# Threshold updates on GpSimd, even counts on ScalarE, and other durations in the plan of a hybrid attention layer

**Trace summary.** One profiled execution on the slowest core, in us unless ns is written; L12 is line 12 of the kernel. 1 busy time (PEld: TensorE's weight loads), 2 busy tenths in 40 slices (PEclk: granted clock), 3 DMA queues, 4 the chain that ended last, 5 costly groups with the idle time before them and its releaser, 6 DMA issues.

```text
span 1340.5 us, 27735 instructions; the slowest of 8 cores (1333.8 to 1340.5 us)
## 1 busy us (share of the span) xinstructions
PE 981.5 (73%) x7908; PEld 530.0 (40%) x7908; DVE 910.9 (68%) x2200; ACT 972.4 (73%) x1720; POOL 318.5 (24%) x768
## 2 busy tenths in 40 slices
PE   3066640089998978888789788788878888877775
PEld 3032220067775534444344344344444444433332
DVE  1545677733334677788888888888887888887531
ACT  2044757655555667768789789899989899897774
POOL 2374210044441132322222222212121112111100
PEclk9586555599999988889899899999999999999999
DMA  8833120087742120110110110101010001000000
GB/s 229 264 104 102 52 57 0 0 248 218 203 133 71 43 68 9 56 56 23 34 56 20 37 51 7 56 2 56 1 51 7 35 22 51 6 1 17 1 17 16
DMA packets 61715, 83.09 MB, mean 62 GB/s; under 512 B 19200, under 2 KB 39424, under 8 KB 61568
## 3 DMA queue, kind: packets, MB, share of 16 engines
q1 hardware_dynamic: 61568, 81.33, 19.9%
HBM read 68.15 MB, written 13.09 MB: 61 GB/s over the span
## 4 chain that ended last, share of the span: by engine, by line
PE 51%; ACT 18%; issue 13%; DVE 10%; DMA 3%; SPq 2%; POOL 1%; ACTq 0%; DVEq 0%; POOLq 0%
PE psx L786 9%; ACT sb_mb L1659 6%; ACT sb_P L1667 5%; PE psx L880 4%; PE psx L1029 4%; PE psx L982 3%; PE psx L984 3%; PE psx L972 3%; ACT sb_rr L1645 3%; PE psx L1036 3%; PE psx L973 3%; PE psx L901 3%; DMA sb_cf<-w_in 3%; DVE sb_sc L1327 2%; PE psx L1007 2%
## 5 line engine op out<-in xcount | busy, mean ns | idle before, releaser
L1667 ACT ACTIVATE sb_P<-psx 128x512 bf16<-128x512 f32 x676 | 418.0, 625 | 115.1 <-PE psx L958 58.6
L1388 DVE TENSOR_SCALAR_CACHE_REDUCE sb_mb<-sb_sc,sb_bis 128x1664 bf16<-128x1664 f32 (+13 forms) x159 | 243.6, 1533 | 73.7 <-POOL sb_bis L1781 70.7
L1645 ACT ACTIVATE sb_rr<-psx,sb_wabs 128x512 f32<-128x512 f32 (+4 forms) x376 | 251.6, 680 | 34.2 <-PE psx L910 16.1
L1327 DVE SCALAR_TENSOR_TENSOR sb_sc<-sb_rr,sb_wsgn,sb_sc 128x512 f32<-128x512 f32 (+4 forms) x329 | 227.6, 692 | 31.7 <-ACT sb_rr L1645 16.3
L1659 ACT ACTIVATE sb_mb<-sb_sc,sb_bis 128x2464 bf16<-128x2464 f32 (+14 forms) x145 | 212.7, 1467 | 44.0 <-DVE sb_bis L1407 34.5
L786 PE MATMUL psx<-sb_w_in_b,sb_hT 128*128 128x512 bf16 (+2 forms) x800 | 184.4, 377 | 15.4 <-DVE sb_sga L1232 3.6
L1029 PE MATMUL psx<-sb_KA_ckv,sb_P 128*128 128x129 bf16 x1088 | 105.9, 222 | 43.4 <-ACT sb_P L1667 39.6
L901 PE MATMUL psx<-sb_KT,sb_qiT 128*128 128x512 bf16 (+3 forms) x304 | 108.5, 359 | 21.9 <-ACT sb_rr L1645 17.1
L1029 PEld LDWEIGHTS psx<-sb_KA_ckv,sb_P 128*128 128x128 bf16 x1088 | 74.1, 98 | 116.6 <-issue 95.7
L786 PEld LDWEIGHTS psx<-sb_w_in_b,sb_hT 128*128 128x128 bf16 x800 | 77.0, 101 | 99.4 <-issue 37.8
L982 PE MATMUL psx<-sb_qbT,sb_KT 128*128 128x512 bf16 x272 | 107.2, 394 | 9.3 <-DVE sb_mb L1417 5.5
(11 more groups left out here) (236 smaller groups left out, 1852.7 us busy)
## 6 DMA issues: line engine op xcount, KB each, us to landing
sb_xb<-xp SPq DMA_DIRECT2D x32, 512.0 KB, 3.6
y_p<-sb_xb SPq DMA_DIRECT2D x16, 512.0 KB, 2.6
sb_sc<-w_in SPq DMA_DIRECT2D x12, 512.0 KB, 7.6
sb_cf<-c_kidx SPq DMA_DIRECT2D x32, 128.0 KB, 3.2
sb_cf<-c_ckv SPq DMA_DIRECT2D x16, 256.0 KB, 3.2
sb_cf<-c_k SPq DMA_DIRECT2D x16, 256.0 KB, 4.0
sb_cf<-c_v SPq DMA_DIRECT2D x16, 256.0 KB, 5.1
sb_sc<-c_ckv SPq DMA_DIRECT2D x16, 256.0 KB, 3.0
```

The source lines that it names most:

```text
L1327: e.scalar_tensor_tensor(out=dst, in0=rr[no % NRR][:, 0:n], scalar=wsgn[:, h:h + 1], in1=dst, op0=ALU.mult, op1=ALU.add).then_inc(sig("dve ...
L1388: e.tensor_scalar(out=t["mb"][:, 0:nd], in0=t["sc"][:, 0:nd], scalar1=bis[:, 0:1], scalar2=None, op0=ALU.is_ge, op1=ALU.add, accum_out=bis ...
L1645: e.activation(out=rr[no % NRR][:, 0:n], in_=w_bank("dot", key)[:, 0:n], func=AF.Relu, scale=wabs[:, h:h + 1]).then_inc(sig("act_idx", "rr ...
L1667: e.activation(out=Pt[no % 3][0:f["nk"], :], in_=bank(no % 2)[0:f["nk"], :], func=AF.Exp).then_inc(sig("act_att", "P", no), 1)
```

**Starting point.**

- median of 3 runs: 1341.51 us (1339.04 to 1410.52)
- profiled execution: 1342.08 us
- its span, slowest core (7): 1340.5 us
- spans of the 8 cores: 1333.8 to 1340.5 us
- granted TensorE clock, mean of a core: 0.892 to 0.896
- busy TensorE / ScalarE / VectorE / GpSimd: 981.5 / 972.4 / 910.9 / 318.5 us
- chain that ended last: TensorE 51%, ScalarE 18%, issue 13%, VectorE 10%

**Computes.**

```python
def dsa_attend(k, v, k_idx, pos_k, rel_bias, n_top, q, q_idx, w_idx, pos_q):
    dots = jnp.einsum('bthd,bsd->bths', q_idx, k_idx).astype(jnp.float32) * (IDX_DIM ** -0.5)
    score = jnp.einsum('bths,bth->bts', jax.nn.relu(dots), w_idx.astype(jnp.float32))
    score = jnp.where(chunk_admissible(pos_q, pos_k)[None], score, -jnp.inf)
    _, sel = lax.top_k(score, n_top)          # n_top = 256
    ...
    logits = jnp.einsum('btkgd,btjkd->btkgj', qg, k_sel).astype(jnp.float32) * (B_HEAD_DIM ** -0.5) + bias
    p = jax.nn.softmax(logits, axis=-1).astype(v.dtype)
    o = jnp.einsum('btkgj,btjkd->btkgd', p, v_sel)
```

**Patch.** In the prompt's tiles the even halvings are now counted on ScalarE and the odd ones on VectorE (before: even on VectorE, odd on ScalarE), so that ScalarE counts 10 of 19 in place of 9. Every threshold of a prompt tile is worked out on GpSimd, also behind a VectorE count. The planner's durations and its TensorE rate are other numbers, and so the orders of all engines may differ.

```diff
-PE_RATE = 2100.0
+PE_RATE = 2390.0
...
     def counters(it, i):
 
-        return ("ACT", "DVE") if i == S else ("ACT",) if it % 2 else ("DVE",)
+        return ("ACT", "DVE") if i == S else ("DVE",) if it % 2 else ("ACT",)
 
     def updater(it, i):
 
-        return "POOL" if counters(it, i) == ("ACT",) else "DVE"
+        return "DVE" if i == S else "POOL"
...
-            e = {"x0": {"ACT": 1.3}, "x1": {"DVE": 0.3, "POOL": 0.9}, "x2": {"DVE": 0.8}, "hT": {"ACT": 1.1}, "g0a": {"ACT": 1.1},
+            e = {"x0": {"ACT": 1.04}, "x1": {"DVE": 0.15, "POOL": 0.65}, "x2": {"DVE": 0.66}, "hT": {"ACT": 0.9}, "g0a": {"ACT": 0.62},
...
         if k == "R":
-            return {"ACT": 0.14 + width(s_[1:]) / 1100.0}
+            return {"ACT": 0.145 + width(s_[1:]) / 1200.0}
         if k == "A":
-            return {"DVE": 0.22 + width(s_[1:]) / 960.0}
+            return {"DVE": (0.13 if s_[3] else -0.1) + width(s_[1:]) / 960.0 if width(s_[1:]) > 256 else 0.4}
...
-            return {"ACT": 0.4 + n / 1200.0} if counters(*s_[1:]) == ("ACT",) else {"DVE": 0.2 + n / 960.0}
+            return {"ACT": 0.28 + n / 1200.0} if counters(*s_[1:]) == ("ACT",) else {"DVE": 0.13 + n / 957.0}
...
             return {"PE": 512.0 * ((2 if u[1] == "m" else 1) + (1 if f["mask"] else 0) + (1 if f["bias"] is not None else 0)) / PE_RATE,
-                    "ACT": 0.57}
+                    "ACT": 0.48}
         if k == "pv":
-            return {"PE": (516 if s_[2] == "m" else 400) / PE_RATE}
+            return {"PE": 0.222 if s_[2] == "m" else 0.12}
         if k == "bu":
-            return {"DVE": 0.9 if s_[2] == S else 0.65} if updater(*s_[1:]) == "DVE" else {"POOL": 0.9}
+            return {"DVE": 0.93 if s_[2] == S else 0.62} if updater(*s_[1:]) == "DVE" else {"POOL": 0.75}
...
         if k == "mask":
-            return [("DVE", ("bu", NITER - 1, s_[1]))]
+            return [(updater(NITER - 1, s_[1]), ("bu", NITER - 1, s_[1]))]
...
-        po.wait_ge(*at("sgn", i, it))
-        e.tensor_scalar(out=bis[:, 7:8], in0=bis[:, 4:5], scalar1=n - 2.0 * TOPK + 1.0, scalar2=wid[:, 0, it:it + 1], op0=ALU.is_le,
-                        op1=ALU.mult).then_inc(sig("pool_bis", "d", i, it), 1)
+        if counters(it, i) == ("ACT",):
+            po.wait_ge(*at("sgn", i, it))
+            e.tensor_scalar(out=bis[:, 7:8], in0=bis[:, 4:5], scalar1=n - 2.0 * TOPK + 1.0, scalar2=wid[:, 0, it:it + 1], op0=ALU.is_le,
+                            op1=ALU.mult).then_inc(sig("pool_bis", "d", i, it), 1)
+        else:
+            po.wait_ge(*at("c", i, it))
+            e.tensor_scalar(out=bis[:, 7:8], in0=bis[:, 1:2], scalar1=TOPK - 0.5, scalar2=wid[:, 0, it:it + 1], op0=ALU.is_ge,
+                            op1=ALU.mult).then_inc(sig("pool_bis", "d", i, it), 1)
         po.wait_ge(*at("tw", i, it))
         po.wait_ge(*at("d", i, it))
-        e.tensor_tensor(out=bis[:, 0:1], in0=bis[:, 7:8], in1=bis[:, 6:7], op=ALU.add).then_inc(sig("pool_bis", "t", i, it + 1), 1)
+        dst = bis[:, 3:4] if it == NITER - 1 else bis[:, 0:1]
+        e.tensor_tensor(out=dst, in0=bis[:, 7:8], in1=bis[:, 6:7], op=ALU.add).then_inc(sig("pool_bis", "t", i, it + 1), 1)
```

More of the change, by code:

```diff
@@ L307, in parts @@
             name, i = s_[1:]
-            e = {"x0": {"ACT": 1.3}, "x1": {"DVE": 0.3, "POOL": 0.9}, "x2": {"DVE": 0.8}, "hT": {"ACT": 1.1}, "g0a": {"ACT": 1.1},
[L309 to L314, removed]
+            e = {"x0": {"ACT": 1.04}, "x1": {"DVE": 0.15, "POOL": 0.65}, "x2": {"DVE": 0.66}, "hT": {"ACT": 0.9}, "g0a": {"ACT": 0.62},
+                 "g0b": {"DVE": 0.25, "POOL": 0.65}, "g0c": {"DVE": 2.1, "POOL": 0.6, "SP": 0.2}, "g1a": {"ACT": 0.48}, "g1b": {"DVE": 0.6},
+                 "g5a": {"ACT": 0.48}, "g5b": {"DVE": 0.6}, "g2": {"ACT": 0.48}, "g3": {"ACT": 0.75, "POOL": 0.9, "SP": 0.3},
+                 "g4": {"ACT": 0.48}, "kT": {"DVE": 0.7}, "ql0": {"ACT": 0.48}, "ql1": {"DVE": 0.6}, "qpe": {"DVE": 2.1},
+                 "qp": {"DVE": 0.6}, "qb": {"ACT": 1.17}, "qi": {"DVE": 0.88}, "oT": {"ACT": 0.9}, "uv": {"DVE": 0.6}, "mT": {"ACT": 0.9},
+                 "y0": {"DVE": 0.6}, "y1": {"DVE": 0.6}, "ya": {"ACT": 1.04}, "yb": {"DVE": 0.15, "POOL": 0.65}, "yc": {"DVE": 1.2, "SP": 0.1},
+                 "sob": {"DVE": 0.6}}[name]
             if name == "g3" and has_idx(i):
```

**Predicted.** The prediction saw no single owner between 536 and 1206 us, with ScalarE fullest and engines partly waiting on a guessed order. ScalarE's +10 us and VectorE's -24 us made -14 us: 1328 us, between 1300 and 1356.

**Outcome.** The kernel now needs 1.0% less time.

The changed kernel takes 1329.59 us (median of 5 runs) where the kernel before, with its runs on the same chips added, takes 1341.78 us. The ratio is 0.9895, 95% interval 0.986 to 0.993: 1.05% faster, about 14 us. Two of the five runs before and one of the five after were in a slower state (in the one after, four cores had a granted clock of 0.78), so ratios and spans compare only the other runs, and the medians differ by 12 us and not by 14. Its profiled execution took 1330.64 us, with spans of 1319.1 to 1328.8 us (mean of the eight cores 1323.3, before 1336.6).

A forecast was written before the change was run, and what follows sets the result against it.

The forecast's parts named there:

- VectorE's relief: Prompt searches, 14 tiles: 140 updates (60 us) and 14 counts (23 us) leave VectorE, 83 us; quarter to third returned, -24 us.
- ScalarE pays half of its 21 us: Prompt searches: one more count in each of 14 tiles adds 21 us to ScalarE, half paid, +10 us.
- its two rows: Two stages between 536 and 1206 us: ScalarE 91 and 94% busy, VectorE 82 and 83%, TensorE 83 and 84%.
- Durations as traced take away idle time: All engines' orders: planning with traced durations should take away part of the idle time; no separate size given.
- GpSimd's longer way: Threshold chain of 14 searches: 0.300 + 0.193 us on GpSimd replace 0.427 us, 9 us more in all, beside other work.
- The rival: ScalarE is the limit, its counts precede exponentials TensorE awaits; all 21 us and more paid, 1365 us; slower by over 2%: 0.1.

**Why the prediction was right in its time and wrong in most of its reasons.**

The forecast was 1328 us, 24 us returned by VectorE's relief and 10 us paid by ScalarE, and 1329.59 us was measured. The step that failed is the one that turned VectorE's relief into time. As neither term is borne out, that their sum came within 2 us is luck.

**VectorE's relief returns a quarter to a third of itself.** Refuted for the updates. With 140 threshold updates moved from VectorE to GpSimd and every other instruction kept in the old order, VectorE's busy time fell from 910.9 to 867.6 us, and the kernel became 0.4% slower (ratio 1.004, 1.0025 to 1.0055). With the same work moved and the order planned for it, it became 0.57% faster. The other way round, with both moves and then the 126 updates behind VectorE's counts given back to VectorE in the kept good order, 38 us more of VectorE's time raised 0.9916 only to 0.9925 (by the mean span of the cores 0.9904 to 0.9930, 3 to 4 us).

**The main cause** is thus, for the updates, the order in which the planner places instructions once it has less to place on VectorE, not the time that VectorE is spared: same work, other order, 1.004 against 0.9943. Where the order helps can be read in the traces. The searches of tiles 2 to 8 run nearly back to back or overlap, and between their first and last count no engine counted for 203.1 us before and for 193.3 after; of 13.3 us gained in the mean span 12.7 are there when tile 8 has made its last count. ScalarE's counts begin sooner after their thresholds: summed over these tiles they waited 35 us before, 38 with the updates moved in the old order, 18 with them moved in a new order, 25 in the changed kernel, and still 20 in the good order with VectorE's updates given back. In the kernel before, 8 of the 35 us went by with exponentials and 5 with relus that stood ahead of the counts in ScalarE's order. For the exchange of even and odd counts the cause is not shown to this degree. It gives 0.98% alone, with VectorE 24.5 us less busy and ScalarE's counts waiting 31 us, and was not run in the old order, so its own worth and that of the order made with it stay mixed.

That each engine takes its instructions in turn is seen in the kernel with the updates moved and the old order kept: a count of ScalarE whose threshold was there at 594.98 us began at 596.28, behind two copies and an exponential. The Trainium skill, "PSUM — Partial Sum Buffer", section "Engine vs sequencer instructions", says "ScalarE/VectorE/GpSimdE queues are strict FIFO"; the trace agrees in this halving.

**ScalarE pays half of its 21 us.** No such cost shows. Its busy time rose by 14 us (972.4 to 986.8), but exchanging the even and odd counts alone, which gives ScalarE all of it, made the kernel 0.98% or 13 us faster (ratio 0.9902). By the prediction's own rates that exchange would have cost 10 us and returned 6 to 8 of VectorE's 24.5. What ScalarE's counts cost by themselves was not measured apart. ScalarE was 91 to 94% busy late in the kernel, yet between 536 and 804 us it was busy for 219 of 268 us and had room. The two lines, before and after (PE, weight load, DVE, ACT, POOL, clock, DMA share, GB/s):

```profile
536.00:804.00 268.00, 220.04 (x1621) 115.15 (x1622) 220.40 (x587) 219.12 (x431) 69.13 (x192) 0.95 0.13 42
```
```profile
536.00:804.00 268.00, 228.75 (x1753) 120.25 (x1752) 205.31 (x496) 234.41 (x461) 121.97 (x356) 0.98 0.12 40
```

TensorE is busy for 4% more of this stretch (228.75 against 220.04 us) and ScalarE for 7% more. The prediction took its two rows from late stages, and the gain was made in the early ones.

**Durations as traced take away idle time.** Refuted as a general help. The new durations alone made the kernel 0.92% slower; with the moved work they changed it by -0.21%, which is inside the intervals; over the four pairs they cost 0.36% on average.

**Which move.** Either one is enough. Averaged over the two sets of durations, the kernels stand at 1.0046 with neither, 0.9947 with the updates moved, 0.9935 with the exchange and 0.9906 with both. The parts do not add: the sum of the single gains is larger than the gain of both.

**The sizes.** VectorE was forecast to fall by 83 us and fell by 63; the 140 updates alone took 43 off its busy time where their rows sum to 60. Rows' durations overlap: in the kernel before, an update is listed from 602.01 us while the gate product ahead of it runs until 602.10. GpSimd's longer way was forecast to cost 9 us hidden beside other work, with 0.300 us for its first operation; behind a VectorE count that operation took 0.387 us in the changed kernel (median of 126) and 0.318 us with the updates moved in the old order. From the end of a VectorE count to its threshold the mean was 1.09 us in tiles 2 to 8 and 1.14 in tiles 9 to 15 before; with the updates moved in the old order it was 1.16 and 1.23 us.

**The rival.** ScalarE's counts ahead of the exponentials, 1365 us: no kernel with the exchange was slower than the one before.

**What stays open.** Why the planner does better with either move isn't shown: it is a greedy scheduler, and two kernels with the same work and other durations differ by up to 0.92%. So some of each kernel's half per cent may be luck of the order, although the moves came out ahead in all six of the kernels that planned one or both. Open as well is how much of the exchange's 1% is its order: the same work, with VectorE's own updates, took 0.9902, 0.9925 and 0.9968 in three orders, all faster than before. In the old order the moved updates lose 6 us behind tile 8 (539.5 us from there to the end before, 545.6 with them), after being 1.5 us ahead. The searches account for it: in tiles 9 to 15 no engine counted for 237.6 us before, for 245.0 with the updates moved in the old order and for 238.6 in the changed kernel. In these tiles the way from a VectorE count to its threshold grew by 5.5 us in sum (72.1 to 77.6) and ScalarE's wait by 6.2 (29.5 to 35.7), while the way behind ScalarE's counts fell by 4.1. The changed kernel makes the like up by overlap: tile 11 begins its first count 3.0 us before the last one of tile 10 ends, where before it began 7.4 us after. The granted clock is a little higher in the changed kernel (0.899 to 0.907 against 0.892 to 0.896 of full speed), and how much of the 14 us it gives wasn't separated. It doesn't rank the kernels: the change with VectorE's updates back had a mean of 0.900 and a mean span of 1332.5 us, both moves with the old durations 0.898 and 1324.6 us.

**What to carry to other kernels.**

Where a program fixes each engine's order ahead of time, a change of where work is done is two changes, and the order may be the larger one, as it was for the updates here. Test them apart: keep the old order and move the work, then keep the new order and move it back. An order planned with better durations isn't by that a better order, so time several. And look also at the stretches where a serial chain runs back to back: here the gain was made there, and not where the busiest engine was fullest.

**What the runs showed of the hardware.**

GpSimd's longer operations cost a threshold little. With the updates moved and the old order kept they took 0.318 + 0.195 us in the path in place of VectorE's 0.208 + 0.219 (medians), and from the end of VectorE's count to the threshold it was 1.16 us on average in tiles 2 to 8 in place of 1.09. In one halving shown it was even sooner, 0.81 in place of 1.83 us, as no other work stood ahead of it. The busy time that small instructions add is less than the sum of their rows, as neighbours overlap: taking away 140 pairs of 0.427 us (60 us) cut VectorE's busy time by 43 us, 0.31 us a pair.
